# Sparse-attention value products of four query tiles in one bank, in half-width pieces, with three score banks

### What does this kernel compute?

```python
s = einsum('bgqtd,bgnd->bgqtn', q, kc) * scale
p_cmp = softmax(where(cmask, s, NEG), axis=-1) * has_cmp[:, None]
o_cmp = einsum('bgqtn,bgnd->bgqtd', p_cmp, vc)           # 31 compressed keys
...
# selected blocks: with 8 blocks and top-16, all causal blocks are taken
p = softmax(where(dist >= 0, q @ ks.T * scale + bias, NEG));  o_slc = p @ vs
# window of 512 over 512 positions: causal attention with other keys and values
p = softmax(where(mask, q @ kw.T * scale + bias, NEG));       o_win = p @ vw
o = gates[..., 0:1] * o_cmp + gates[..., 1:2] * o_slc + gates[..., 2:3] * o_win
...
a = p[:, :, 0] - lam * p[:, :, 1];  o_diff = a @ v       # differential heads
```

### What was edited?

For the sparse heads, but for the last group, the four tiles of a group are now one unit: their ten products with the values run together after the fourth tile, each as two products with half of the queries (64 stationary columns), which write partitions 0 to 63 and 64 to 127 of the bank; the bank holds the four results side by side. Probabilities wait in `PT` (relaid) and `sq`, and one VectorE product scales the four results where nothing is to be added, else four calls do. Of PSUM, three banks hold scores and one holds turned probabilities, so a turn now waits for the copy of the one before it, and scores for the exponential three slots back. Probabilities of the compressed branch are multiplied by gate and inverse sum before they are turned, so that their result is taken with an add and a copy in place of eight calls for each tile. Two projection jobs change places, and a few scratch places move with them.

```diff
-             ("dq", 3), ("dk", 3), ("mt", 4), ("mt", 6), ("mt", 5)]
+             ("dk", 3), ("dq", 3), ("mt", 4), ("mt", 6), ("mt", 5)]
...
+    last_group = [s for s in range(last_nsa - NT + 1, last_nsa + 1)]
+    units = []
+    for s in turned:
+        if slots[s][0] != "nsa" or s in last_group:
+            units.append((s,))
+        elif slots[s][3] == NT - 1:
+            units.append(tuple(range(s - NT + 1, s + 1)))
+    unit_at = {u[-1]: n for n, u in enumerate(units)}
+    unit_of = {s: n for n, u in enumerate(units) for s in u}
+    of_upto = [sum(1 for u in units[:n + 1] if slots[u[0]][0] != "diff") for n in range(len(units))]
+    od_upto = [n + 1 - of_upto[n] for n in range(len(units))]
+    def place_of_probs(s):
+
+        kind, h, b, i = slots[s]
+        if kind == "cmp":
+            return 0, 6 * P, 2 * P
+        if kind == "diff":
+            return (0, 0, (i + 1) * P) if s > last_nsa and i % 2 == 0 else (1, 0, (i + 1) * P)
+        if i == NT - 1:
+            return 1, 0, NT * P
+        first = 6 * P if i == 0 and s < last_free and (s // NT) % 2 else (0, P, 3 * P)[i]
+        return 0, first, (i + 1) * P
+
+    def held_by(s):
+
+        which, lo, n = place_of_probs(s)
+        mine = [unit_of[x_] for x_ in range(s) if x_ in turn and place_of_probs(x_)[0] == which
+                and place_of_probs(x_)[1] < lo + n and lo < sum(place_of_probs(x_)[1:])]
+        return max(mine, default=None)
...
-        PROJ, SCORE, TURN, OUTP = ps[0:2], ps[2:4], ps[4:6], ps[6:8]
+        PROJ, SCORE, TURN, OUTP = ps[0:2], ps[2:5], ps[5], ps[6:8]
...
-            PT = sb("PT", [P, 2, 512], F32, attention)
+            PT = sb("PT", [P, 1024], F32, attention)
...
+        def probs(s):
+
+            which, lo, n = place_of_probs(s)
+            return (PT, sq)[which][:, lo:lo + n]
...
-                if s >= 2 and slots[s - 2][0] == "diff" and slots[s - 2][2] == 1:
-                    pe.wait_ge(s_comb, sum(1 for z in slots[:s - 1] if z[0] == "diff" and z[2] == 1))
-                elif s >= 2:
-                    pe.wait_ge(s_exp, s - 1)
+                if s >= 3 and slots[s - 3][0] == "diff" and slots[s - 3][2] == 1:
+                    pe.wait_ge(s_comb, sum(1 for z in slots[:s - 2] if z[0] == "diff" and z[2] == 1))
+                elif s >= 3:
+                    pe.wait_ge(s_exp, s - 2)
...
+                elif kind == "cmp":
+                    pe.wait_ge(s_weighed, i + 1)
...
+                if n >= 1:
+                    pe.wait_ge(s_pt, n)
...
             def values(s):
-                if s not in turn:
+                if s not in unit_at:
                     return
-                kind, h, b, i = slots[s]
-                n = turn[s]
+                n = unit_at[s]
+                kind, h, b, _ = slots[s]
                 bank = OUTP[n % 2]
                 pe.wait_ge(s_evac, needed(slots[s], ("dv",)))
-                pe.wait_ge(s_pt, n + 1)
-                if n >= 2 and slots[turned[n - 2]][0] == "diff":
+                pe.wait_ge(s_pt, turn[s] + 1)
+                if n >= 2 and slots[units[n - 2][0]][0] == "diff":
                     pe.wait_ge(s_odf, od_upto[n - 2])
                 elif n >= 2:
                     pe.wait_ge(s_of, of_upto[n - 2])
+                g = h // HEADS_PER_GROUP
                 if kind == "cmp":
                     for g in range(GROUPS):
-                        mm = nc.tensor.matmul(bank[:, g * 256:(g + 1) * 256], PT[:, n % 2, g * P:(g + 1) * P],
+                        mm = nc.tensor.matmul(bank[:, g * 256:(g + 1) * 256], probs(s)[:, g * P:(g + 1) * P],
                                               vc_bd[:, g, :], start=True, stop=True)
+                elif len(units[n]) > 1:
+
+                    for s_ in units[n]:
+                        i = slots[s_][3]
+                        for j in range(i + 1):
+                            v = v_nsa[:, b, j, g * HD:(g + 1) * HD]
+                            for half in (0, HD):
+                                mm = nc.tensor.matmul(bank[half:half + HD, i * HD:(i + 1) * HD],
+                                                      probs(s_)[:, j * P + half:j * P + half + HD], v,
+                                                      start=j == 0, stop=j == i)
                 else:
-                    g = h // HEADS_PER_GROUP
+                    i = slots[s][3]
                     for j in range(i + 1):
                         v = v_nsa[:, b, j, g * HD:(g + 1) * HD] if kind == "nsa" else v_diff[:, j, h * P:(h + 1) * P]
-                        mm = nc.tensor.matmul(bank[:, 0:v.shape[1]], PT[:, n % 2, j * P:(j + 1) * P], v,
+                        mm = nc.tensor.matmul(bank[:, 0:v.shape[1]], probs(s)[:, j * P:(j + 1) * P], v,
                                               start=j == 0, stop=j == i)
                 mm.then_inc(s_pv, 1)
...
+                if held_by(s) is not None:
+                    act.wait_ge(s_pv, held_by(s) + 1)
+                nc.scalar.copy(probs(s), TURN[:, 0:w]).then_inc(s_pt, 1)
...
+                    nc.vector.tensor_tensor(z, z, cstat[:, i, 3, :].unsqueeze(2).to_broadcast([P, NSA_HEADS, NC]),
+                                            ALU.mult).then_inc(s_weighed, 1)
...
-                    m = mix[:, i, 512 + h * HD:512 + (h + 1) * HD]
-                    if b == 0 and h < late_head:
-                        nc.vector.tensor_scalar(m, bank[:, 0:HD], coef[:, s:s + 1], None, ALU.mult).then_inc(s_of, 1)
-                    else:
+                    if b or h >= late_head:
                         dve.wait_ge(s_of, of_upto[n] - 1)
-                        nc.vector.scalar_tensor_tensor(out=m, in0=bank[:, 0:HD], scalar=coef[:, s:s + 1], in1=m,
-                                                       op0=ALU.mult, op1=ALU.add).then_inc(s_of, 1)
+                    first = b == 0 and h < late_head
+                    if first and len(units[n]) > 1:
+
+                        z = bank[:, 0:NT * HD].rearrange("p (t n) -> p t n", t=NT)
+                        c = coef[:, s - NT + 1:s + 1].unsqueeze(2).to_broadcast([P, NT, HD])
+                        ins = nc.vector.tensor_tensor(mix[:, :, 512 + h * HD:512 + (h + 1) * HD], z, c, ALU.mult)
+                    for s_ in () if first and len(units[n]) > 1 else units[n]:
+                        i = slots[s_][3]
+                        m = mix[:, i, 512 + h * HD:512 + (h + 1) * HD]
+                        z = bank[:, i * HD:(i + 1) * HD] if len(units[n]) > 1 else bank[:, 0:HD]
+                        if first:
+                            ins = nc.vector.tensor_scalar(m, z, coef[:, s_:s_ + 1], None, ALU.mult)
+                        else:
+                            ins = nc.vector.scalar_tensor_tensor(out=m, in0=z, scalar=coef[:, s_:s_ + 1], in1=m,
+                                                                 op0=ALU.mult, op1=ALU.add)
+                    ins.then_inc(s_of, 1)
                 else:
+                    i = slots[s][3]
                     dve.wait_ge(s_of, of_upto[n] - 1)
-                    for h in range(NSA_HEADS):
-                        z, c = bank[:, h * HD:(h + 1) * HD], cstat[:, i, 3, h:h + 1]
-                        m = mix[:, i, 512 + h * HD:512 + (h + 1) * HD]
-                        if h < late_head:
-                            ins = nc.vector.scalar_tensor_tensor(out=m, in0=z, scalar=c, in1=m, op0=ALU.mult, op1=ALU.add)
-                        else:
-                            ins = nc.vector.tensor_scalar(m, z, c, None, ALU.mult)
+                    m, n = mix[:, i, 512:512 + late_head * HD], late_head * HD
+                    nc.vector.tensor_tensor(m, m, bank[:, 0:n], ALU.add)
+                    ins = nc.vector.tensor_copy(mix[:, i, 512 + n:1024], bank[:, n:512])
```

More of the change, by code:

```diff
@@ L288, in hymba_block @@
     last_diff_qk = {h: max(i for i, x_ in enumerate(slots) if x_[:2] == ("diff", h)) for h in range(DIFF_HEADS)}
+    last_free = min(i for i, x_ in enumerate(slots) if x_[0] == "diff")
     cmp_slot = [i for i, x_ in enumerate(slots) if x_[0] == "cmp"]
@@ L335, in hymba_block @@
     turn = {s: n for n, s in enumerate(turned)}
-    of_upto = [sum(1 for x_ in turned[:n + 1] if slots[x_][0] != "diff") for n in range(len(turned))]
-    od_upto = [n + 1 - of_upto[n] for n in range(len(turned))]
+    last_group = [s for s in range(last_nsa - NT + 1, last_nsa + 1)]
[24 more added lines that the diff above has]
+        return max(mine, default=None)
     turns_upto = [sum(1 for x_ in turned if x_ <= s) for s in range(n_slots)]
@@ L485, in hymba_block @@
         s_qk, s_add, s_exp, s_comb = sem("s_qk"), sem("s_add"), sem("s_exp"), sem("s_comb")
+        s_weighed = sem("s_weighed")
         s_turn, s_pt, s_pv, s_of, s_odf = sem("s_turn"), sem("s_pt"), sem("s_pv"), sem("s_of"), sem("s_odf")
@@ L648, in low_done @@
             eng.wait_ge(s_dlo if by_dve[k] else s_split, sum(by_dve[m] == by_dve[k] for m in range(k + 1)))
-        SHARE = OUTP[(len(turned) - 1) % 2][:, 256:512]
```

(47 more changed lines are left out.)

### What does the profiler show before the change?

How to read it: one execution, slowest core, us unless ns; L and a number is a source line. 1 busy time by engine, 2 the same in 40 slices (tenths; PEclk the granted TensorE clock), 3 DMA queues, 4 the chain that set the end, 5 groups by cost and what they waited for, 6 DMA issues and landing times.

```text
span 650.2 us, 11350 instructions
## 1 busy us (share of the span) xinstructions
PE 638.5 (98%) x4029; PEld 571.1 (88%) x4029; DVE 452.8 (70%) x957; ACT 354.5 (55%) x697; POOL 245.5 (38%) x152
## 2 busy tenths in 40 slices
PE   8999999999999999999999999999999999999996
PEld 7888998988899887888888899999999998888884
DVE  5435437655656887634279898888988898788984
ACT  7646435879565568625332464444454456655653
POOL 4766344575161542453302103435353320121521
PEclk9999999999999999999999999999999999999999
DMA  8979979479997998997399957878777668989813
GB/s 245 274 177 232 256 201 230 109 196 329 278 233 174 228 203 217 188 229 206 111 305 283 257 162 245 256 231 253 219 241 216 198 219 318 318 243 257 291 64 129
DMA packets 116007, 146.58 MB, mean 225 GB/s; under 512 B 5252, under 2 KB 73968, under 8 KB 115952
## 3 DMA queue, kind: packets, MB, share of 16 engines
q1 hardware_dynamic: 96936, 110.49, 53.9%
q0 software_dynamic: 16352, 30.84, 27.2%
q10 hardware_dynamic: 2664, 4.53, 2.0%
HBM read 139.53 MB, written 59.00 MB: 305 GB/s over the span
## 4 chain that ended last, share of the span: by engine, by line
PE 95%; DVE 2%; DMA 1%; issue 1%; POOL 1%; ACT 0%; DVEq 0%; ACTq 0%; POOLq 0%
PE bank L821 10%; PE bank L823 10%; PE bank L822 10%; PE bank L1161 8%; PE bank L1159 8%; PE bank L1160 8%; PE bank L840 7%; PE bank L842 7%; PE bank L841 7%; PE bank L1001 6%; PE bank L977 3%; PE bank L961 3%; PE bank L962 2%; PE bank L1040 1%; DMA rows<-in_cmp_pos_v_dram 1%
## 5 line engine op out<-in xcount | busy, mean ns | idle before, releaser
L766 POOL TENSOR_TENSOR w_lo<-raw,w_hi 128x1024 fp32r<-128x1024 f32 (+1 forms) x63 | 156.9, 2493 | 225.6 <-ACT w_hi L1202 224.7
L1202 ACT CAST w_hi<-raw 128x1024 fp32r<-128x1024 f32 (+2 forms) x123 | 127.1, 1039 | 123.2 <-PE bank L1161 44.9
L1676 DVE CUSTOM_DVE_ANT_0 bank<-bank,bias 128x128 f32<-128x128 f32 (+3 forms) x96 | 47.6, 497 | 75.8 <-PE bank L962 40.0
L1833 DVE TENSOR_TENSOR w_lo<-raw,w_hi 128x1024 fp32r<-128x1024 f32 (+1 forms) x61 | 72.9, 1195 | 12.9 <-ACT w_hi L1202 12.9
L840 PE MATMUL bank<-xT_hi,w_hi 128*128 128x512 f32 x200 | 79.9, 399 | 0.0
L842 PE MATMUL bank<-xT_hi,w_lo 128*128 128x512 f32 x200 | 78.7, 394 | 0.0
L841 PE MATMUL bank<-xT_lo,w_hi 128*128 128x512 f32 x200 | 78.6, 393 | 0.0
L1159 PE MATMUL bank<-xs,w_hi 128*128 128x256 f32 x256 | 72.3, 282 | 0.0
L1161 PE MATMUL bank<-xs,w_lo 128*128 128x256 f32 x256 | 72.2, 282 | 0.0
L1160 PE MATMUL bank<-xs,w_hi 128*128 128x256 f32 x256 | 72.2, 282 | 0.0
L787 POOL DMA_DIRECT2D down_sums<-in_w_down_dram x21 | 23.3, 1111 | 109.6 <-DMA down_sums<-in_w_down_dram 54.9
(11 more groups left out here) (287 smaller groups left out, 1703.8 us busy)
## 6 DMA issues: line engine op xcount, KB each, us to landing
raw<-mixed_sums SPq DMA_DIRECT2D x32, 512.0 KB, 4.8
raw<-in_w_gate_dram SPq DMA_DIRECT2D x22, 512.0 KB, 4.8
raw<-in_w_in_dram SPq DMA_DIRECT2D x20, 512.0 KB, 5.5
down_sums<-in_w_down_dram POOLq DMA_DIRECT2D x17, 512.0 KB, 8.7
mixed_sums<-in_w_up_dram SPq DMA_DIRECT2D x16, 512.0 KB, 10.8
mixed_sums<-in_w_gate_dram SPq DMA_DIRECT2D x16, 512.0 KB, 9.1
mixed_sums<-mixed_sums POOLq DMA_DIRECT2D x16, 512.0 KB, 12.6
raw<-in_w_up_dram SPq DMA_DIRECT2D x14, 512.0 KB, 4.8
```

The lines of the kernel that those rows point to most:

```text
L766: nc.gpsimd.tensor_tensor(wv_lo(k)[:, 0:n], raw_at(k)[:, 0:n], wv_hi(k)[:, 0:n].bitcast(F32), ALU.subtract).then_inc(s_split, 1)
L1202: nc.scalar.copy(wv_hi(k)[:, 0:n], raw_at(k)[:, 0:n]).then_inc(s_whi, 1)
L1833: nc.vector.tensor_tensor(wv_lo(k)[:, 0:n], raw_at(k)[:, 0:n], wv_hi(k)[:, 0:n].bitcast(F32), ALU.subtract).then_inc(s_dlo, 1)
```

### What were the times without the change?

| what | before |
|---|---|
| time, median of 3 (lowest to highest) | 651.25 us (651.13 to 651.65) |
| profiled execution: time, span of the core | 652.01 us, 650.2 us |
| granted TensorE clock, mean | 0.999 |
| busy: PE / PE weight load / DVE / ACT / POOL | 638.5 / 571.1 / 452.8 / 354.5 / 245.5 us |
| share of the ending chain on PE | 95% |
| sparse value products (L1001, from `v_nsa`) | 320 records, 43.4 us busy, 128x128 stationary, 64 moving columns |
| PE busy in 60 to 120, 120 to 180, 180 to 240 us | 59.5, 59.3, 58.8 us |
| DMA share in the same stretches, and in 240 to 300 us | 0.90, 0.84, 0.91, and 0.98 |

### Faster or slower?

New time over old: 1.0146, so slower.

The changed kernel took 659.82 us (median of 4 runs, 659.37 to 664.25) against 651.23 us: a ratio of 1.0146, 95% interval 1.0102 to 1.0190. It is slower, where 642 us were forecast with a range of 635 to 655.

A forecast was written before the change was run, and what follows sets the result against it. TensorE was taken to bound the kernel where the change acts. From 651.25 us, 10 us expected of the halves' 16 us came off and 1 us for transfers was added: about 642 us, range 635 to 655 us.

The forecast's parts named there:

- That TensorE's stream sets the time: Attention: TensorE, busy 58.8 to 59.5 us of every 60 us, bounds the kernel, so only microseconds off its stream count.
- the two halves run side by side: Sparse value products: pairs of 64-column records take about 0.058 us, 300 pairs 17.4 us against 33.3 us; 16 us go.
- the changes of width: Borders between half-width and full-width products: 0.12 us at each of 30 borders, 3.6 us in all.
- the single bank of turned probabilities costs about as much: Turns in attention: each waits for the copy just before it, costing about the 1.5 and 0.7 us taken back elsewhere.
- the 2.2 us of waits: TensorE's waits for VectorE: third score bank and weighted compressed probabilities can take back 1.5 and 0.7 us.
- The calls saved on VectorE: VectorE's calls in attention: saving them is off the path but for a short wait.
- The charge for transfers: Transfers, at 0.84 to 0.98 of their engines' time, may hold back 1 us of what is won.
- The other side: Halves one after another: pace adds 1.5 us, borders 3.6 us, less 1 us of waits, 655 us; slower by over 0.2%: 0.30.

### Why was the prediction wrong?

**The main cause.** The change makes TensorE's sparse value products cheaper by 11 to 13 us, and loses more than that in waits that it lays bare and in the lower clock that follows them. The single PSUM bank for turned probabilities is the largest part: with two such banks (and two for scores) back the changed kernel took 649.1 us in place of 659.8, and the new deal of the banks alone slowed the kernel before from 651.1 to 665.9 us. The gathering of a head's value products behind its fourth tile is the second: with banks as before and products of full width the kernel took 660.5 us, 9.4 us over the 651.1, and without the weighting of the compressed probabilities as well 662.5 us. Left in it beside the grouping are the changed places of the probabilities and two projection jobs in changed order, which were not tried apart. In steps from the kernel before: 651.1, plus 9.4 for grouping, weighting and what comes with them, plus 12.1 for the single bank (672.6 us), less 12.8 for the halves, 659.8 us.

**That TensorE's stream sets the time held** for its work, and the saving was sized well; but the chain now also ran through ScalarE, for whose copies TensorE waited. The prediction read from narrow products in the trace that 64 stationary columns pass at 0.058 us a record, and bet that the two halves run side by side, for 16 us less 3.6 us at the changes of width, of which it counted on 10. The trace after shows 40 records in 1.32 us where twenty of full width would take 2.2; products of full width put back cost 12.8 us with one bank and 11.4 us with two. In the Trainium skill, TensorEngine Tiling (Array Packing), Key Properties, it is said that different tiles of the array can load weights and multiply in parallel. The trace agrees: loads and products of the two halves start 0.006 to 0.007 us apart, and the next pair 0.052 us later, so a pair takes the 0.058 us of the prediction. The same section of the Trainium skill's page TensorEngine Tiling (Array Packing) says that a change of tiling mode drains the engine. The trace agrees with some 0.23 us for each run of halves between full-width operations, 3.5 us for the 15 groups.

**The step that failed first: "the single bank of turned probabilities costs about as much"** as the 2.2 us of waits that the third score bank and the weighting were to take back. The new deal of the banks, the third score bank's gain included, measured 10.7 us in the changed kernel and 14.8 us alone. The prediction named the dependency (a turn now waits for the copy just before it) but gave its price without a row, and what stands before the copy in ScalarE's order has no part in it. In the changed kernel TensorE waited 13.3 us for such copies, where before it never did. The longest wait, 2.11 us, lay behind two weight casts that took 1.98 us together; the next four lay behind a cast each, or behind a table load and an activation. Before, the same two casts stood ahead of a copy too, and two banks let that copy come late at no cost to TensorE.

**The step that was missing: what the value products covered.** The prediction counted only their length. They stood between short operations of three steps out of four; with them gone, with banks as before and products of full width, TensorE waited 1.18 us at one place for the combined differential probabilities, 4.1 us in all against 1.5 us before, and the plan of projection pieces that fills the steps was left as it was but for two that change places. The third score bank was meant to loosen the wait of the scores; in the changed kernel's trace that wait is gone, but those 1.5 us are far less than the turned bank cost. Whether other filling would win the 9 us back was not tried.

**The clock was not in the sum at all.** In the changed kernel the granted clock was 0.986 in the profiled execution, the slowest of the four, against 0.999. The 12.2 us that its span grew are 13.0 us more of idle time and 8.6 us from work done at the half clock, after waits of 2.11 us and less, less 9.4 us of work. In the other three executions the clock was 0.992 to 0.994, which costs 3 to 5 us of the 8.6 us by which the median grew. The prediction's terms took every wait at its own length.

**The calls saved on VectorE** were off the path, as forecast: taking the weighting of compressed probabilities away, and so bringing those calls back, moved 660.5 us to 662.5 us, within the spread of these runs (658.6 to 665.0 us). But the weighting was to take back a wait of 0.7 us, and its own multiplication held TensorE up for 3.3 us with two banks. **The charge for transfers**, 1 us, has little to show for it: in the changed kernel TensorE waits once for a transfer, 0.6 us, which it did not before. Through ScalarE a transfer can cost more: with two banks and halves, one wait of 1.7 us stood behind a cast that had waited 4.9 us for its weights.

**The other side had the right sign for a wrong reason.** The prediction's slower case, 655 us, supposed halves that run one after another. They run side by side, and the time was above its range of 635 to 655 us all the same.

### What carries over to other kernels?

When buffers are dealt out anew, price a lost one by what stands ahead of its reader in that engine's order, not by the length of the read: one bank less for turned probabilities, whose copy takes 0.3 to 0.6 us, cost 11 to 15 us. A piece of work that is taken out of a stream in order is also taken out as cover for the waits around it, so look at the operations on either side of it before it is moved. Narrow products side by side pay when many stand in one run: here a run of 40 records saved 0.8 us, and runs of 4 to 16 saved nothing.

### What did the runs show of the hardware?

- Products with 64 stationary columns that write the two halves of PSUM's partitions by turns pass in pairs, 0.058 us a pair or 0.029 us a record, against 0.111 us for a record with 128 columns; a run of them pays about 0.23 us at its ends.
- The granted clock fell to 0.50 after TensorE had stood idle for 2.11 us, having been busy for about three quarters of the 2 us before, and stayed there for more than 6 us of full work. After a single wait of 1.18 us, in the run with banks as before and full width, it was 0.50 from 161 to 167 us, while other waits of the same length, such as one of 1.21 us in the run with the single bank alone, were followed by no fall. What decides between the two is open here.
- The time of one kernel spreads more where it has waits: with two banks and halves 647.0 us at a clock of 0.998 and 653.9 us at 0.994 for the same code, against 650.6 to 652.9 us for the kernel before. The clock's own loss is 2.6 us of those 6.9 us.
